# Splitting the gated branch's recurrence on VectorE around the first layer's panel of keys

## The diff under test

VectorE did all four chunks behind the tiles of queries (panel 0); now it does chunks 0 and 1 there, and chunks 2 and 3 behind the tiles of keys (panel 1). ScalarE's high parts of chunks 0 and 1 move from panel 2 to the last unit of panel 1, those of chunks 2 and 3 stand together in the last unit of panel 2. VectorE's low parts of chunks 0 and 1 stand behind the moved chunks in panel 1, those of chunks 2 and 3 behind panel 2.

```diff
 # ScalarE, panel(st), in the loop over the units l
-                    if st.index == 2 and l >= 1:
-                        lru_high(range(2) if l == 1 else range(l, l + 1))
+                    if st.index == 1 and l == 3:
+                        lru_high(range(2))
+                    if st.index == 2 and l == 3:
+                        lru_high(range(2, LC))
 # VectorE, panel(st), behind the tiles
-                if st.index == 0:
-                    lru_scan()
-                if st.index == 1:
-                    lru_low()
+                if st.index <= 1:
+                    lru_scan(range(2 * st.index, 2 * st.index + 2))
+                if st.index in (1, 2):
+                    lru_low(range(2 * st.index - 2, 2 * st.index))
-            def lru_scan():
+            def lru_scan(chunks):
...
-                for t in range(LC):
+                for t in chunks:
...
-            def lru_low():
-                for t in range(LC):
+            def lru_low(chunks):
+                for t in chunks:
```

## The computation

```python
xr, gr, q, k, v = jnp.split(h @ ev_w_in[e], N_EVEN_SPLITS, axis=-1)   # 512 columns each
xr = causal_dwconv(xr, ev_conv_w[e], ev_conv_b[e])
hr = rg_lru(xr, ...)          # h_t = a_t * h_(t-1) + u_t, over 512 tokens
ya = hr * jax.nn.gelu(gr)
q = rms_norm(q.reshape(bsz, seq, SB_HEADS, HEAD_DIM), ev_qn_g[e])
k = rms_norm(k.reshape(bsz, seq, SB_HEADS, HEAD_DIM), ev_kn_g[e])
yb = stick_breaking(q, k, v.reshape(bsz, seq, SB_HEADS, HEAD_DIM))
mix = jnp.concatenate([ya, yb], axis=-1) @ ev_w_out[e]
```

## Baseline

| what | value |
|---|---|
| time, median of 3 runs | 3071.97 us (3071.59 to 3072.86) |
| the profiled execution: its time | 3073.54 us |
| the profiled execution: its span | 3071.8 us |
| granted TensorE clock over the span | 0.981 |
| TensorE matmul / weight load busy | 2922.8 us (95%) / 2375.1 us (77%) |
| VectorE busy | 1750.8 us (57%) |
| ScalarE / GpSimd busy | 1224.8 us (40%) / 1073.0 us (35%) |
| the three panels, from the first tile's square to the barrier | 116.6 to 175.0 us of the span |

### Profiler output for the unedited kernel

One profiled execution on the slowest core, in us unless ns is written; L12 is line 12 of the kernel. 1 busy time (PEld: TensorE's weight loads), 2 busy tenths in 40 slices (PEclk: granted clock), 3 DMA queues, 4 the chain that ended last, 5 costly groups with the idle time before them and its releaser, 6 DMA issues.

```text
span 3071.8 us, 40435 instructions
## 1 busy us (share of the span) xinstructions
PE 2922.8 (95%) x13857; PEld 2375.1 (77%) x13860; DVE 1750.8 (57%) x2176; ACT 1224.8 (40%) x2070; POOL 1073.0 (35%) x474
## 2 busy tenths in 40 slices
PE   7999999999899999998899999999899999899999
PEld 5767788877677888887668888888787887788887
DVE  7567676775656373674844444574566726553333
ACT  3574522224645232344632222565445653332221
POOL 1312344443223444443124444444103440144443
PEclk9999999999999999999999999999999999999999
DMA  6245263642012333332023333332002320033332
GB/s 214 76 158 185 82 204 102 194 137 84 21 55 82 96 96 96 90 90 62 8 62 96 96 96 96 91 91 90 29 1 77 91 79 4 28 96 96 96 93 92
DMA packets 366013, 278.91 MB, mean 91 GB/s; under 512 B 13490, under 2 KB 321075, under 8 KB 365875
## 3 DMA queue, kind: packets, MB, share of 16 engines
q1 hardware_dynamic: 364624, 276.77, 29.9%
q10 hardware_dynamic: 1251, 0.33, 0.0%
HBM read 274.96 MB, written 2.10 MB: 90 GB/s over the span
## 4 chain that ended last, share of the span: by engine, by line
PE 66%; DVE 4%; ACT 2%; issue 2%; POOL 0%; DVEq 0%; ACTq 0%; POOLq 0%
PE banks L1064 13%; PE banks L1059 12%; PE banks L1068 12%; PE banks L993 6%; PE banks L999 6%; PE banks L996 6%; PE banks L1382 1%; PE banks L968 1%; PE banks L1268 1%; PE banks L1452 1%; PE banks L1061 1%; PE banks L1350 0%; PE banks L1349 0%; PE banks L1348 0%; PE banks L1344 0%
## 5 line engine op out<-in xcount | busy, mean ns | idle before, releaser
L854 POOL TENSOR_TENSOR w_lo<-w_raw,w_hi 128x1024 fp32r<-128x1024 f32 (+1 forms) x423 | 1029.2, 2433 | 1840.2 <-ACT w_hi L1600 1839.2
L1600 ACT ACTIVATE w_hi<-w_raw 128x1024 fp32r<-128x1024 f32 (+1 forms) x424 | 445.6, 1051 | 1130.1 <-PE banks L1068 809.1
L993 PE MATMUL banks<-w_hi,h_hi 128*128 128x512 f32 x960 | 386.6, 403 | 8.6 <-ACT h_hi L1770 7.2
L999 PE MATMUL banks<-w_lo,h_hi 128*128 128x512 f32 x960 | 379.1, 395 | 0.7 <-POOL w_lo L854 0.7
L996 PE MATMUL banks<-w_hi,h_lo 128*128 128x512 f32 x960 | 378.3, 394 | 0.7 <-DVE h_lo L535 0.7
L1059 PE MATMUL banks<-h_hi,w_hi 128*128 128x512 f32 x1280 | 338.8, 392 | 6.1 <-ACT h_hi L1779 6.1
L1064 PE MATMUL banks<-h_lo,w_hi 128*128 128x512 f32 x1280 | 321.1, 391 | 2.5 <-DVE h_lo L535 2.4
L1059 PEld LDWEIGHTS banks<-h_hi,w_hi 128*128 128x128 f32 x1280 | 240.8, 188 | 63.3 <-issue 7.7
L1064 PEld LDWEIGHTS banks<-h_lo,w_hi 128*128 128x128 f32 x1280 | 240.2, 188 | 57.8 <-DVE h_lo L535 8.5
L1068 PE MATMUL banks<-h_hi,w_lo 128*128 128x512 f32 x1152 | 284.5, 389 | 0.0
L1068 PEld LDWEIGHTS banks<-h_hi,w_lo 128*128 128x128 f32 x1152 | 216.2, 188 | 44.9
(11 more groups left out here) (324 smaller groups left out, 4510.9 us busy)
## 6 DMA issues: line engine op xcount, KB each, us to landing
Z<-in_ada_w SPq DMA_DIRECT2D x64, 512.0 KB, 5.2
w_raw<-in_m_w_up SPq DMA_DIRECT2D x64, 512.0 KB, 3.9
w_raw<-in_m_w_down SPq DMA_DIRECT2D x64, 512.0 KB, 3.5
w_raw<-in_kv_w SPq DMA_DIRECT2D x48, 512.0 KB, 3.7
w_raw<-in_ffn_w_gate SPq DMA_DIRECT2D x44, 512.0 KB, 3.7
w_raw<-in_ffn_w_up SPq DMA_DIRECT2D x44, 512.0 KB, 3.7
tmp<-in_ada_w SPq DMA_DIRECT2D x32, 512.0 KB, 4.4
w_raw<-in_ffn_w_down SPq DMA_DIRECT2D x32, 512.0 KB, 3.6
```

Source lines behind the costliest of these rows:

```text
L854: pool.tensor_tensor(wlo[j][:, 0:n], raw[j][:, 0:n], whi[j][:, 0:n], ALU.subtract).then_inc(s_wlo, 1)
L993: pe.matmul(t, hh, wh, start=k == 0, stop=False)
L999: mm = pe.matmul(t, hh, wl, start=False, stop=k == DC - 1)
L1600: act.activation(whi[par][:, 0:kc * P], raw[par][:, 0:kc * P], ACT.Copy).then_inc(s_whi, 1)
```

## Expected

The prediction took TensorE to bound the kernel; 4.2 us of wait and 1.85 us of clock summed to 6.05 us saved at the barrier, giving a forecast of 3066.0 us, range 3064.6 to 3069.0 us.

## Measured

Run time stayed within half a per cent, down by 0.27%.

The changed kernel took 3064.88 us (median of 11 runs, 3061.45 to 3069.70), the kernel before 3072.70 us in the same set (3070.70 to 3078.30). The ratio is 0.9973, 95% interval 0.9964 to 0.9983. Taken of 3072.70 us that is 8.3 us less, with an interval from 5.2 to 11.1 us; the medians themselves lie 7.8 us apart. A second set gave 0.9976 (0.9966 to 0.9985), 7.4 us less by the ratio and 6.6 us by the medians.

The account below looks back on a forecast made before the run.

Parts of the forecast that it names:

- The wait: In the panel of values, TensorE's wait for the first key tile falls from 4.87 to about 0.7 us: 4.2 us saved.
- The clock: Between the first two transposes, the clock granted at 0.50 behind the long wait is left alone: 1.85 us come back.
- The barrier: Moved half ends near 165.9 us, ScalarE's last copy near 169 us; the barrier moves by the full 6.05 us, no slack left.
- The way to a slower kernel: Each of six moved operations stretched from 0.69 to 2.51 us costs 10.9 us ahead of the barrier: 3076.8 us; slower 0.04.
- What lies behind the barrier: The stretch after the barrier: nothing seen there that waits for another clock, so no gain or loss in the sum.

## Looking back

### Why the prediction was right ahead of the barrier and wrong behind it

The main cause of the measured gain: half of the recurrence no longer stands on VectorE between the squares of the first tile of keys and its normalisation, so TensorE, which transposes that tile between the matmuls of the values, waits for it 0.68 us instead of 4.87 us, and no longer runs on a halved clock behind that wait. From the last matmul ahead of the transposes to the first one behind the next barrier the kernel took 26.90 us instead of 32.94 us, 6.04 us less; in second traces of both it was 26.88 and 33.09 us. With the two moved chunks of the recurrence alone put back behind the queries the wait was 4.87 us and the stretch 33.17 us again. The time of the whole kernel fell by more, 8.3 us in one set of runs and 7.4 us in another; what makes up the rest is not shown.

Point by point:

- The wait. Forecast: 0.7 us are left, 4.2 us saved. Measured: 0.68 us left, 4.19 us saved. What is left is ScalarE's, as forecast: a high part of the recurrence stands ahead of the keys' first square. In a run with these high parts moved back into the panel of values the wait was gone and the stretch another 0.91 us shorter.
- The clock. Forecast: 1.85 us come back, as the clock was granted at 0.50 behind the long wait. Measured: it is 1.00 behind the short one, and the first two transposes stand 3.25 us apart instead of 5.11, 1.86 us less. It was shown apart from the wait: with TensorE kept busy in the kernel before by 20 matmuls whose results are overwritten, the tile came as late as ever, yet the clock stayed at 1.00 and the stretch took 1.85 us less. With work as in the changed kernel but a wait of 3.81 us put back, the clock fell to 0.50 again and 4.73 of the 6.04 us were lost.
- The barrier. Forecast: the moved half is done in time, with no slack, and nothing is given back. Measured: it ends at 165.78 us, ScalarE's last copy at 168.90 us after 0.40 us of idling for TensorE, and the barrier comes 6.11 us earlier. The way to a slower kernel that the prediction named, each of the six moved operations stretched from 0.69 to 2.51 us beside GpSimd, did not come about: the products took 0.68 and 0.69 us, and GpSimd ran nothing between 160.06 and 169.05 us. Its price was also some 1 us too high, as two of the six are scans, which take 1.22 and 1.23 us here and not 0.69.
- What lies behind the barrier. This is the step that failed. The prediction saw nothing there that would change, put this term of its sum at nothing, and left 1.4 us on the fast side of its 3066.0 us. It held a time within 0.2% of the kernel before to be likelier (0.53) than a larger gain (0.43). The ratio of 0.9973, on the 3071.97 us that the prediction started from, is 3063.7 us: 0.27% faster, and 0.9 us beyond the fast end of 3064.6 us. So the term came out at 2.3 us in one set of runs and at 1.4 us in the other, though neither is clear of the noise. The prediction gave no reason for its 1.4 us; the three runs of the kernel before that it had lay within 1.3 us. What the traces showed in its place: the stretch behind the barrier is not fixed. It took 2886.8 and 2894.3 us in two executions of the same changed kernel, and lay between these in six traces of the kernel before and of edited kernels, in no order that follows the changes. TensorE's busy time there varies from 2770.8 to 2778.0 us for the same matmuls, the rest of the stretch only from 114.3 to 118.0 us, so most of the spread is the speed of TensorE. In the two executions of the changed kernel 5.6 of the 7.5 us were lost between two copies of ScalarE that stand 16.1 us apart in the faster one (from 1526 us on) and 21.7 us in the slower one, where the clock was granted lower (0.79 against 0.96, from 1520 to 1560 us). A range for a gain of 6 us had to hold that.

What stays open: the two sets of runs put the gain at 8.3 us (5.2 to 11.1) and 7.4 us (4.6 to 10.4). Both intervals hold the 6.0 us that the traces locate; both centres lie above it. One place for part of the 1.4 to 2.3 us between is 24 to 34 us behind the barrier: there the clock is 0.83 in both traces of the kernel before and 1.00 in both of the changed one, which is worth 1.6 us. But with ScalarE's high parts moved back the barrier came as early and the clock there was 0.83. And with the two chunks put back behind the queries, where nothing comes earlier, the kernel was still 2.2 us faster than before by its ratio, with an interval from 0.6 us slower to 4.9 us faster. Whether the excess is chance or a small effect of the change was not settled.

### What to carry to other kernels

Where several engines keep a fixed order, look for what stands between a late tile's inputs and its last operation, and move work that nobody waits for yet behind it; then check that the next barrier has room for it. Price a wait of TensorE with the slower matmuls behind it: here 4.2 us of waiting cost 6.0. When the gain is a few tenths of a per cent, read it from the stretch where it happens in two traces of each kernel, and give the time of the whole program a range that holds what single executions of the same kernel differ by, here up to 7.5 us behind the barrier.

### What the runs showed of the hardware that was not expected

- Some falls of the granted clock come and go between executions of the same program. From 1520 to 1560 us the changed kernel's clock was 0.96 in one execution and 0.79 in another; from 264 to 276 us that of the kernel before was 0.86 in one and 1.00 in another. Single runs of the kernel before lay within 1.3 us in the first three, and from 3067.86 to 3077.74 us in a later set of 28. The Trainium skill, "TensorE: Matmul & The Clock Gate", section "What's actually happening", says that the number of slow matmuls at the start of one and the same kernel varies from run to run; the traces here show such a variation far behind the start.
- VectorE and GpSimd slow each other down, in either direction. A product on VectorE that takes 0.69 us elsewhere took 2.70 us (140.50 to 143.20 us in the changed kernel) while GpSimd worked on a weight tile's low part until 142.65 us; this half was known from the trace before the change. GpSimd's own operation took 3.38 us from 139.27 us, against 2.40 us elsewhere, with one of VectorE's scans running as it began, until 140.46 us. The Trainium skill, "SBUF — State Buffer", section "SBUF: two separate sides", calls the ports that these two engines share an exclusive lock: when a VectorE operation with two inputs in SBUF meets a GpSimd operation that reads SBUF, the one that starts first holds them for its whole instruction and the other fully waits. These durations agree with it to about 0.2 us on both sides.
